# Five more dense steps ahead of an attention wait, and three ahead of the recurrence's wait for its inverted triangles

## The chip, the cores and the metric

The kernel runs on one core of one Trainium2 chip. The metric is the device time of one execution in microseconds (us). Before the change the median of 3 runs is 2222.05 us (2220.85 to 2223.23).

## The reference, cut to what matters

Two transformer blocks, 512 tokens of width 1024, float32. The first block has four mixers side by side, each gated and summed, and then a feed-forward part; one of the mixers is a recurrence over 4 heads of 64 channels. The second block has two layers, each with 12 attention heads, 4 heads that attend to 256 memory tokens, and a feed-forward part; the second layer rotates q and k.

```python
# first block, a recurrence over the tokens
sa = einsum('bhij,bhj->bhi', state, a_t)
state = state * w_t + sa * b_t + v_t * k_t
out_t = einsum('bhij,bhj->bhi', state, r_t)
...
gates = sigmoid(p[..., OFF_G:])            # 4 branches x 1024 columns
merged = sum(gates[:, :, b] * y_b for b in range(4))
x = x + gt1 * (merged @ w_o)
# second block, layer 0 (fox) and layer 1 (dilated, with rotated q and k)
q, k, v, qm = split(xn @ w_in)
mix = attention(q, k, v)                   # 12 heads
mem_out = memory_attention(qm, mn, w_mem_kv)   # 4 heads, 256 keys
h = h + merge_heads(concat(mix, mem_out)) @ w_out
```

## The kernel before, in words

Every engine has its own program, written out by hand in order; they meet at counted semaphores. Each dense product is done as three float32r products (w_hi by h_hi, w_hi by h_lo, w_lo by h_hi), all of them at L1674. A weight "piece" is 128 x 1024; its high part and its low part stand in a ring of 4 slots, filled by GpSimd's queue (`load_high` L491, then a negation L497 and an accumulating load L500 in `load_low`). A slot is loaded again when TensorE has begun the piece after it (`w_used`). A product of 8 blocks is cut into four "steps" of two blocks, six matmuls of 128x512 each (`product_steps`, a generator that yields after each step); a product of 2 blocks is one step. Before its first matmul a product waits until the PSUM bank that it writes is free: `freed[at]` holds the semaphore and the count with which the engine that read the bank's last tile has let it go.

**The recurrence** (TensorE from L2104). The first block's recurrence is solved in 16 chunks of 32 tokens. For it VectorE inverts small triangles in 31 dependent steps (L754, L755); SyncE writes the result to HBM (L436) and reads it back into `tT` in 8 transfers (L443), and TensorE waits for `tT_in` (8 transfers) before chunk 0. In each chunk TensorE has three small groups (L2106 and L2108; L2114; L2118 to L2127), and after each of them it takes one dense step from `beside()`: 52 steps in all, of which 48 fit beside the 16 chunks and 4 are done behind them. The step beside place 0, 1 or 2 of a chunk is called here place 0, 1, 2; slot s is place s % 3 of chunk s // 3. The 52 steps are, in order: 4 products of one step (tiles T0 to T3), then four times a gate product of 4 steps and 4 products of one step (T4, T5 to T8; T9, T10 to T13; T14, ...; T19, ...), then 4 gate products of 4 steps (T24 to T27). The tiles go round 4 banks, so a tile needs the bank of the tile four before it. They are read on VectorE (`gate_steps`, L1163, which counts `gated`) and on ScalarE (`gate` L1428 and `glu_gate` L1436), and these engines take them at turns fixed in their own programs: `step_beside` of VectorE leaves out turns 0, 10, 16, 18, 24, 26, 32, 34; that of ScalarE takes turns 8, 10, 12, 16, 18, 20, 24, 26, 28, 32, 34, 36, 40, 44. Turn u follows the small copies of place u % 3 of chunk u // 3. When the last chunk's output stands (`rec_o`), SyncE starts loads of 2 MB for a modulation and 1 MB of memory tokens. After the recurrence TensorE has the steps left, `project(2, "gate")`, a transposition L2139 that waits for `o_normed`, and VectorE goes on from that transposition (L832).

**The attention** (`attention(layer, ready)` of TensorE). Both layers have 32 units: 8 pairs of heads, first the two memory pairs, by 4 blocks of 128 queries. A unit is `scores` (banks 2 and 3), a maximum and an added mask or bias on VectorE (`top_of`, L925, L927), the exponentials on ScalarE (`exponents`, L1602), the division on VectorE (`divided`, L933, L935), a transposition (`turned`, L1883), a copy (L1610) and the product with the values (`output`, L1897). Beside them TensorE makes the 18 projections q, k, v of the six pairs (`BESIDE_PIECES`, 4 steps each, banks 0 and 1 by turns) and 14 shorter steps of the output product (L1817). `FIRST_STEPS` says how many steps come ahead of `scores(0)` and between it and `scores(1)`; `steps_of(u)` how many come in iteration u; `DONE_AT`, worked out from both, in which iteration each piece is complete, and by that when the other engines take it. Ahead of the first of these steps TensorE waits until banks 2 and 3 are free: bank 2 holds the last projection of the memory queries, which VectorE scales (L862) after it has finished the norm. In layer 0 VectorE takes each q and k out of its bank (`scaled`, L862); in layer 1 ScalarE copies it (`rope_copy`, L1364), SyncE swaps its halves by 4 transfers into the one room `work[:, 4]` (L475; for a piece it waits until the piece before has been taken), and VectorE rotates it three iterations after `DONE_AT` (`rotated`, L869 to L871). A v is scaled by VectorE (L877), turned by TensorE (L1796) and copied (L883).

Of the kernel before, what the change touches and what calls it, by code (L numbers as in the profile page):

```python
# [137 lines left out]

HEAD_PIECES = ["memq0", "memq1"]
BESIDE_PIECES = [f"{name}{pair}" for pair in range(NP) for name in "qkv"]  # L140
FIRST_STEPS = (2, 4)


def steps_of(u):

    return 3 if u < 11 or u % 4 == 1 else 2


def done_at():
# [10 lines left out]
DONE_AT = done_at()  # L160
# [34 lines left out]
def build(nc, A, out):  # L195
# [17 lines left out]
    with ExitStack() as ctx:  # L213
# [48 lines left out]
        def place(sizes, at=0):  # L262

            parts = {}
            for name, shape in sizes:
# [7 lines left out]
                elif len(shape) == 4:  # L273
# [27 lines left out]
                     at=base_at + 7 * T)  # L301
# [215 lines left out]
        def _(dve):  # L517
# [321 lines left out]
            def vector_layer(layer):  # L839
# [24 lines left out]
                def rotated(name):  # L864

                    i, dst = turn(name), (q if name[0] == "q" else kk)[:, int(name[1:]), :]
                    t, u = turn_room(1, i), work[:, 4, :]
                    dve.wait_ge(S("rope_in"), 16 + 64 * (ROPED.index(name) + 1))
                    do(dve.tensor_tensor(u, u, work[:, 3, :], ALU.mult))  # L869
                    do(dve.tensor_tensor(t, t, work[:, 2, :], ALU.mult))  # L870
                    do(dve.tensor_tensor(dst, t, u, ALU.add), "taken")  # L871
# [40 lines left out]
                def top_of(u):  # L912
                    pair, qb, width, at = UNITS[u]
                    need("scores")
                    src, top = banks8[:, 2:4, 0:width], small[:, 33 + u % P_SETS, 0:2]
                    if pair < NP:
                        if u >= P_SETS:
                            dve.wait_ge(S("probs_turned"), 2 * (before + u - P_SETS + 1))
                        if layer == 0:
                            dve.wait_ge(S("forget_in"), 16 * (pair + 2))  # L920
                            bias = forget_bias[pair % 2][:, :, 0:width]
                        else:
                            bias = masks[:, at:at + width].unsqueeze(1).broadcast_to((P, 2, width))
                        pr = probs[u % P_SETS][:, :, 0:width]
                        do(dve.tensor_tensor(pr, src, bias, ALU.add), "scores_read")  # L925
                        src = pr
                    do(dve.tensor_reduce(top, src, AX.X, ALU.max, negate=True), "scores_read")  # L927
# [9 lines left out]
                def beside(u):  # L937

                    if layer == 0:
                        forgotten(u)  # L940
                    for name, at in zip(BESIDE_PIECES, DONE_AT):
                        if u == at + taken_after(name, layer):
                            if name[0] == "v":
                                value_taken(name)
                            elif layer:
                                rotated(name)
                    for name, at in zip(BESIDE_PIECES, DONE_AT):
                        if u == at + 1:
                            if name[0] == "v":
                                value_scaled(name)  # L950
                            elif layer == 0:
                                scaled((q if name[0] == "q" else kk)[:, int(name[1:]), :], HD ** -0.5 if name[0] == "q" else 1.0)
                            else:
                                skip(1)

                top_of(0)
                divided(0)
                for u in range(len(UNITS) + 2):
                    if u + 1 < len(UNITS):
# [320 lines left out]
        def _(act):  # L1280
# [16 lines left out]
            def skip(tiles):  # L1297
                n.next("tile", tiles)
                n.value["bank"] += tiles
# [271 lines left out]
            for layer in range(2):  # L1571
                if layer == 0:
                    high_and_squares(8 * FF_GROUPS, lambda k: mix_gain[:, k:k + 1], lambda k: V("g_final1", k))
                    n.next("squares_total")
                    need("second_square")
                    do(act.activation(work[:, 4, :], work[:, 4, :], ACT.Sqrt, bias=small[:, 38, 0:1], scale=1.0 / D), "rms_ready")
                else:
                    high_and_squares(X_DONE[1] - 8, lambda k: V("g_mix2", 8 + k))
                if layer == 0:
                    need("forget_in_abs")  # L1580
                    f = lambda i: work[0:NH, i, :]
                    do(act.activation(f(3), f(1), ACT.Exp))
                    do(act.activation(f(1), f(3), ACT.Ln, bias=1.0), "forget_log")
                    skip(1 + NMP)
                else:
                    skip(NMP)
                before = len(UNITS) * layer

                def pair_high(pair):
                    need("head_out", QB)  # L1590
                    do(act.activation(g_hi[:, pair, :], ps[6][:], ACT.Copy), "head_hi")

                def exponents(u):
                    pair, qb, width, at = UNITS[u]
                    row = small[:, 33 + u % P_SETS, :]
                    act.wait_ge(S("scores_read"), scores_read(layer, u))
                    if u >= P_SETS:
                        act.wait_ge(S("probs_turned"), 2 * (before + u - P_SETS + 1))
                    for g in range(2):
                        pr = probs[u % P_SETS][:, g, 0:width]  # L1600
                        src = pr if pair < NP else ps[2 + g][:, 0:width]
                        do(act.activation(pr, src, ACT.Exp, bias=row[:, g:g + 1], accum_out=row[:, 4 + g:5 + g]),  # L1602
                           "exped" if g else "act_step")

                def kept(u):
                    width = UNITS[u][2]
                    need("probs_turned", 2)
                    if u >= 2:
                        act.wait_ge(S("head_out"), before + u - 1)
                    do(act.activation(at_m["pt"][:, u % 2, :, 0:width], banks8[:, 4:6, 0:width], ACT.Copy), "probs_kept")  # L1610

                exponents(0)
                for u in range(len(UNITS) + 2):
                    if u >= QB + 1 and (u - 1) % QB == 0:
                        pair_high(PAIRS[(u - 1) // QB - 1])
                    if u + 1 < len(UNITS):
                        exponents(u + 1)
                    for name, at in zip(BESIDE_PIECES, DONE_AT):
                        if u == at + 1:
                            if name[0] == "v" or layer == 0:  # L1620
                                skip(1)
                            else:
                                rope_copy(name)
                    if u < len(UNITS):
                        kept(u)
                skip(8)
                high_and_squares(X_DONE[layer], lambda k: V("g_ffn2", 8 * layer + k))
                for group, width in enumerate(FF2_GROUPS):
                    j0 = sum(FF2_GROUPS[:group])
                    for j in range(width):  # L1630
                        for side, c in ((0, cv_m["cv"]), (1, cv_m["cg"])):
                            skip(1)
                            need("conv_scaled")
                            done = 22 * layer + j0 + j
                            if done >= 2:
                                act.wait_ge(S("conv_used"), done - 1)
                            at = (3 * layer + 2) * 44 + 22 * side + j0 + j
                            do(act.activation(c[:, j % 2, :], cv_m["z"][:, side, :], ACT.Identity, scale=V("cw2", at),  # L1638
                                              bias=V("cb2", 44 * layer + 22 * side + j0 + j)), "conv_first")
                        need("conv_summed", 2)  # L1640
                        do(act.activation(cv_m["sg"][:, j % 2, :], cv_m["cg"][:, j % 2, :], ACT.Silu), "conv_gate")
                    skip(8)
# [4 lines left out]
        def _(pe):  # L1647
# [151 lines left out]
            def attention(layer, ready):  # L1799
# [86 lines left out]
                def output(u):  # L1886
# [11 lines left out]
                                           at_m["pt"][:, u % 2, g, P * b:P * b + P], start=(b == 0), stop=(b == width // P - 1))  # L1898
                    mm.then_inc(S("head_out"), 1)

                for at in (2, 3):
                    pe.wait_ge(S(freed[at][0]), freed[at][1])
                if layer:
                    pe.wait_ge(S("mask_in"), 16)
                steps = beside()
                for _ in range(FIRST_STEPS[0]):
                    next(steps)
                scores(0)
                for _ in range(FIRST_STEPS[1]):
                    next(steps)  # L1910
# [183 lines left out]
                    yield from product_steps(open_piece(), 8, *h, "gate")  # L2094

            steps = beside()
            pe.wait_ge(S("tT_in"), 16 * 8)
            pe.wait_ge(S("bd_used"), 18)
            pe.wait_ge(S("s5_y"), 2)
# [211 lines left out]
```

## Time and profile before

| what | value |
| --- | --- |
| median of 3 runs | 2222.05 us |
| profiled execution, its own time | 2216.38 us |
| its span | 2214.6 us |
| TensorE busy | 2099.2 us, 95% |
| VectorE busy | 1290.1 us, 58% |
| GpSimd busy | 844.8 us, 38% |
| ScalarE busy | 466.4 us, 21% |
| mean granted TensorE clock | 0.978 |

The profile shows the one profiled execution. Times within it count from the start of the span. A matmul's busy time includes its way through the array, so that two matmuls that follow each other overlap; what one of them takes of TensorE is the distance from its start to the next one's. In brackets behind a row stands how long the engine had been idle before it and what ended that wait.

### The profile page before, as it was taken

The page shows a single profiled execution, that of the slowest core. Times are in us where ns is not written, and L with a number is a line of the kernel's source. Part 1 is how long each engine was busy: PE and PEld are TensorE (multiplying, and loading weights), DVE is VectorE, ACT ScalarE, POOL GpSimd, SP SyncE. Part 2 cuts the span into 40 slices and gives each one's busy share as a digit, 9 for nine tenths or more (in the row PEclk, how much of TensorE's full clock was granted, in tenths as well). Part 3 has the DMA queues.
Part 4 walks back from the last instruction along what each step waited for, and adds up shares of the span by engine and source line. Part 5 has one row for each costly group of instructions (what it writes and reads, how often), then busy time and mean ns, then how long its engine had stood idle before and what let it go on. Part 6 is the DMA issues. An engine that isn't in the chain of part 4 may idle for free.

```text
span 2214.6 us, 27273 instructions
## 1 busy us (share of the span) xinstructions
PE 2099.2 (95%) x10722; PEld 1669.6 (75%) x10722; DVE 1290.1 (58%) x1798; ACT 466.4 (21%) x852; POOL 844.8 (38%) x1008
## 2 busy tenths in 40 slices
PE   6999898998899999989999999999899999999996
PEld 4778786676788888867777888888676678888885
DVE  7686664448662342574565763727546757637274
ACT  3013301213210000123333210202233432102011
POOL 1333323233444444433222444444422324444442
PEclk7999999999999999999999999999999999999998
DMA  8978776589998988866665889898776648899885
GB/s 285 206 176 190 146 144 143 115 222 244 247 237 187 194 194 196 191 147 153 128 138 132 189 181 203 192 193 181 173 152 133 131 110 188 189 198 193 193 188 123
DMA packets 124615, 394.40 MB, mean 178 GB/s; under 512 B 26028, under 2 KB 28076, under 8 KB 124232
## 3 DMA queue, kind: packets, MB, share of 16 engines
q0 software_dynamic: 96480, 346.20, 72.5%
q1 hardware_dynamic: 28008, 46.45, 6.6%
q8 instruction: 85, 1.39, 0.3%
q14 instruction: 42, 0.34, 0.0%
HBM read 385.63 MB, written 3.94 MB: 176 GB/s over the span
## 4 chain that ended last, share of the span: by engine, by line
PE 76%; DVE 13%; DMA 7%; issue 1%; ACT 1%; SPq 1%; POOL 1%; DVEq 0%; ACTq 0%
PE ps L1674 65%; DMA w_lo<-in_w 4%; PE ps L1703 2%; PE ps L1870 2%; PE ps L1897 1%; PE ps L1883 1%; DMA arena<-in_ada 1%; DMA w_hi<-in_w 1%; DVE work L754 1%; PE ps L2062 1%; DVE small L927 1%; DVE arena L755 1%; DVE arena L637 1%; DVE arena L925 1%; POOL w_lo L497 1%
## 5 line engine op out<-in xcount | busy, mean ns | idle before, releaser
L1674 PE MATMUL ps<-h_hi,w_hi 128*128 128x512 f32 x1760 | 710.9, 404 | 36.6 <-DVE arena L862 14.4
L1674 PE MATMUL ps<-h_lo,w_hi 128*128 128x512 f32 x1760 | 690.7, 392 | 0.0
L1674 PE MATMUL ps<-h_hi,w_lo 128*128 128x512 f32 x1760 | 690.6, 392 | 0.0
L491 POOL DMA_DIRECT2D w_hi<-in_w x334 | 186.6, 559 | 1166.8 <-PE ps L1674 1032.3
L1674 PEld LDWEIGHTS ps<-h_hi,w_hi 128*128 128x128 f32 x1760 | 333.4, 189 | 129.3 <-issue 25.1
L1674 PEld LDWEIGHTS ps<-h_hi,w_lo 128*128 128x128 f32 x1760 | 333.1, 189 | 71.6
L497 POOL TENSOR_SCALAR w_lo<-w_hi 128x1024 fp32r<-128x1024 f32 (+1 forms) x334 | 360.0, 1078 | 69.5 <-DMA w_hi<-in_w 64.0
L1674 PEld LDWEIGHTS ps<-h_lo,w_hi 128*128 128x128 f32 x1760 | 333.8, 190 | 65.7 <-issue 1.9
L500 POOL DMA_DIRECT2D w_lo<-in_w x334 | 300.5, 900 | 105.8 <-POOL w_lo L497 105.8
L1674 PE MATMUL ps<-g_hi,w_hi 128*128 128x512 f32 (+1 forms) x728 | 286.1, 393 | 8.4 <-DMA w_lo<-in_w 6.1
L1674 PE MATMUL ps<-g_lo,w_hi 128*128 128x512 f32 (+1 forms) x728 | 281.5, 387 | 0.0
L1674 PE MATMUL ps<-g_hi,w_lo 128*128 128x512 f32 (+1 forms) x728 | 281.4, 387 | 0.0
L1674 PEld LDWEIGHTS ps<-g_hi,w_hi 128*128 128x128 f32 x728 | 137.4, 189 | 42.8 <-DMA w_lo<-in_w 10.2
L1674 PEld LDWEIGHTS ps<-g_hi,w_lo 128*128 128x128 f32 x728 | 137.6, 189 | 27.9
L1674 PEld LDWEIGHTS ps<-g_lo,w_hi 128*128 128x128 f32 x728 | 137.7, 189 | 26.5 <-issue 0.2
L1638 ACT ACTIVATE arena<-arena,vec 128x512 f32<-128x512 f32 x88 | 71.8, 816 | 397.7 <-DVE arena L976 394.5
L987 DVE TENSOR_TENSOR x<-ps,x 128x512 f32<-128x512 f32 x48 | 33.2, 691 | 155.1 <-PE ps L1674 142.8
L981 DVE SCALAR_TENSOR_TENSOR arena<-arena,vec 128x511 f32<-128x511 f32 x88 | 114.4, 1300 | 3.1
L976 DVE TENSOR_TENSOR arena<-ps,work 128x512 f32<-128x512 f32 x88 | 60.8, 691 | 94.4 <-PE ps L1674 93.1
L1249 DVE TENSOR_TENSOR arena<-arena 128x512 f32<-128x512 f32 x32 | 52.4, 1638 | 82.8 <-ACT arena L1568 82.8
L1259 DVE SCALAR_TENSOR_TENSOR x<-ps,mod,x 128x512 f32<-128x512 f32 x32 | 24.0, 750 | 110.6 <-PE ps L1674 110.6
L1602 ACT ACTIVATE arena<-arena,small 128x128 f32<-128x128 f32 (+3 forms) x96 | 54.0, 563 | 151.7 <-DVE small L927 127.4
(376 smaller groups left out, 2134.4 us busy)
## 6 DMA issues: line engine op xcount, KB each, us to landing
w_hi<-in_w POOLq DMA_DIRECT2D x318, 512.0 KB, 3.9
w_lo<-in_w POOLq DMA_DIRECT2D x318, 512.0 KB, 5.6
arena<-in_ada SPq DMA_DIRECT2D x40, 512.0 KB, 8.2
w_hi<-in_w POOLq DMA_DIRECT2D x16, 384.0 KB, 3.3
w_lo<-in_w POOLq DMA_DIRECT2D x16, 384.0 KB, 5.0
x<-in_ada SPq DMA_DIRECT2D x8, 512.0 KB, 4.5
arena<-forget_sums SPq DMA_DIRECT2D x6, 512.0 KB
work<-arena SPq DMA_DIRECT2D x48, 64.0 KB, 3.3
```

What stands on the lines that cost most here:

```text
L491: pool.dma_start(w_hi[:, q % SLOTS, 0:n], A["w"][q][:, 0:n]).then_inc(S(f"high_in{q % SLOTS}"), 16)
L497: pool.tensor_scalar(w_lo[:, q % SLOTS, 0:n], w_hi[:, q % SLOTS, 0:n].bitcast(F32), -1.0, 0.0, ALU.mult, ALU.add).then_inc(S("negated"), 1)
L500: pool.dma_start(w_lo[:, q % SLOTS, 0:n], A["w"][q][:, 0:n], accum_op=ALU.add).then_inc(S(f"low_in{q % SLOTS}"), 16)
L976: do(dve.tensor_tensor(cv_m["z"][:, side, :], tile()[:], rstd, ALU.mult), "conv_scaled")
L981: do(dve.scalar_tensor_tensor(dst[:, 1:], z[:, :T - 1], w(1), dst[:, 1:], ALU.mult, ALU.add))
L987: update = lambda k: do(dve.tensor_tensor(x[:, k, :], tile()[:], x[:, k, :], ALU.add), "x_done")
L1249: do(dve.tensor_tensor(s, r, r, ALU.mult), "relu_used")
L1602: do(act.activation(pr, src, ACT.Exp, bias=row[:, g:g + 1], accum_out=row[:, 4 + g:5 + g]), "exped" if g else "act_step")
L1638: do(act.activation(c[:, j % 2, :], cv_m["z"][:, side, :], ACT.Identity, scale=V("cw2", at), bias=V("cb2", 44 * layer + 22 * side + j0 + j ...
L1674: mm = pe.matmul(bank, w[:, slot, cols], a(k), start=(k == 0 and i == 0), stop=(k == blocks - 1 and i == 2))
L1703: mm = pe.matmul(banks[i], w[:, slots[i], cols], a(k), start=(k == 0 and j == 0), stop=(k == blocks - 1 and j == 2))
L1870: mm = pe.matmul(ps[2 + g][:, 0:width], at_m["q"][half(g), pair, P * qb:P * qb + P], keys, start=True, stop=not fox)
```

## The change

The two waits at the attention's start move behind the steps that come before `scores(0)`, and these become seven in place of two; the third step of iterations 13, 17, 21, 25 and 29 goes, so that the sum stays 86. The pieces that are complete at that point (q0 and k0) are taken out of their banks ahead of the first division on VectorE and right after the first exponentials on ScalarE; later pieces are taken in the same place of an iteration as before. In the recurrence three of the 52 steps come ahead of the wait for `tT_in`, and one in place of four is left behind the chunks; the turns of VectorE and ScalarE stay as they are.

```diff
-FIRST_STEPS = (2, 4)
+FIRST_STEPS = (7, 4)
 def steps_of(u):
-    return 3 if u < 11 or u % 4 == 1 else 2
+    return 3 if u < 11 else 2
...
 # VectorE, beside(u)
+                    if u:
+                        evicted(u - 1)
+
+                def evicted(done):
+
                     for name, at in zip(BESIDE_PIECES, DONE_AT):
-                        if u == at + 1:
+                        if at == done:
                             if name[0] == "v":
                                 value_scaled(name)
                             elif layer == 0:
...
                 top_of(0)
+                evicted(-1)
                 divided(0)
...
 # ScalarE
+                def evicted(done):
+                    for name, at in zip(BESIDE_PIECES, DONE_AT):
+                        if at == done:
+                            if name[0] == "v" or layer == 0:
+                                skip(1)
+                            else:
+                                rope_copy(name)
+
                 exponents(0)
+                evicted(-1)
...
-                    for name, at in zip(BESIDE_PIECES, DONE_AT):
-                        if u == at + 1:
-                            if name[0] == "v" or layer == 0:
-                                skip(1)
-                            else:
-                                rope_copy(name)
+                    if u:
+                        evicted(u - 1)
...
 # TensorE, attention
+                steps = beside()
+                for _ in range(FIRST_STEPS[0]):
+                    next(steps)
                 for at in (2, 3):
                     pe.wait_ge(S(freed[at][0]), freed[at][1])
                 if layer:
                     pe.wait_ge(S("mask_in"), 16)
-                steps = beside()
-                for _ in range(FIRST_STEPS[0]):
-                    next(steps)
                 scores(0)
...
 # TensorE, recurrence
             steps = beside()
+            for _ in range(3):
+                next(steps)
             pe.wait_ge(S("tT_in"), 16 * 8)
```

## Rows read from the trace of the kernel before

**Rows 1.** The page: the chain that ended last, shares by engine.
```profile
PE 76%; DVE 13%; DMA 7%; issue 1%; ACT 1%; SPq 1%; POOL 1%; DVEq 0%; ACTq 0%
```
**Rows 2.** TensorE in order of time (start us, us): the three waits concerned.
```profile
358.19 0.48 PE L2106 MATMUL ps<-arena 64*64 64x64 f32 x4 [5.82 <-DMA arena<-pair_inverse]
...
992.93 0.79 PE L1674 MATMUL ps<-h_hi,w_hi 128*128 128x512 f32 x1 [9.22 <-DVE arena L862]
...
1603.10 0.80 PE L1674 MATMUL ps<-h_hi,w_hi 128*128 128x512 f32 x1 [5.21 <-DVE arena L862]
```
**Rows 3.** Pieces of the chain that ended last (start us, us, what).
```profile
359.08 2.86 PE ps L1674 x6
...
368.39 1.59 PE ps L1674 x6
...
549.63 10.49 PE ps L1674 x45
```
**Rows 4.** All engines in order of time, chunks 2 and 3 of the recurrence.
```profile
379.79 0.50 PE L1674 MATMUL ps<-g_hi,w_hi 128*128 128x512 f32 x1
...
380.46 0.60 ACT L1428 ACTIVATE arena<-ps 128x512 f32<-128x512 f32 x1
...
381.90 0.50 PE L1674 MATMUL ps<-g_hi,w_hi 128*128 128x512 f32 x1
...
382.37 0.69 DVE L1163 TENSOR_TENSOR work<-ps,arena 128x512 f32<-128x512 f32 x1
...
383.75 0.50 PE L1674 MATMUL ps<-g_hi,w_hi 128*128 128x512 f32 x1
...
384.20 0.60 ACT L1436 ACTIVATE work<-ps 128x512 f32<-128x512 f32 x1
...
386.57 0.50 PE L1674 MATMUL ps<-g_hi,w_hi 128*128 128x512 f32 x1
...
386.73 0.69 DVE L1169 TENSOR_TENSOR work<-work 128x512 f32<-128x512 f32 x1
```
**Rows 5.** Line L443, issue to landing; then the DMA queues from 353 to 354 us.
```profile
DMA to landing us min/median/max: 3.5/4.8/5.4
...
q0 software_dynamic: 44, 0.18, 99.6%
q1 hardware_dynamic: 5, 0.00, 0.8%
```
**Rows 6.** VectorE and TensorE in order of time, behind the recurrence.
```profile
479.78 4.58 DVE L637 SCALAR_TENSOR_TENSOR arena<-arena,small 128x1024 f32<-128x1024 f32 x3
...
483.33 0.50 PE L1674 MATMUL ps<-h_hi,w_hi 128*128 128x512 f32 x1 [2.76 <-DMA w_lo<-in_w]
...
492.81 1.00 DVE L832 SCALAR_TENSOR_TENSOR arena<-ps,vec,arena 128x256 f32<-128x256 f32 x2 [8.45 <-PE ps L2139]
```
**Rows 7.** In order of time: scores(0) of layer 0, the last unit's turn of layer 0.
```profile
997.38 0.70 PE L1870 MATMUL ps<-arena 64*128 64x256 f32 x4
...
1179.21 1.06 PE L1883 MATMUL ps<-con,arena 128*128 128x128 f32 x8 [1.73 <-ACT arena L1610]
```
**Rows 8.** All engines in order of time, layer 1 from scores(0).
```profile
1607.93 0.70 PE L1870 MATMUL ps<-arena 64*128 64x256 f32 x4
...
1609.55 1.28 ACT L1602 ACT_TABLE_LOAD   x1 [16.33 <-DVE small L927]
...
1617.01 0.60 ACT L1364 ACTIVATE arena<-ps 128x512 f32<-128x512 f32 x1
...
1630.02 0.69 DVE L871 TENSOR_TENSOR arena<-arena,work 128x512 f32<-128x512 f32 x1
...
1636.31 1.23 DVE L869 TENSOR_TENSOR work<-work 128x512 f32<-128x512 f32 x1 [3.14 <-DMA work<-arena]
```
**Rows 9.** TensorE in order of time, layer 1: the two longest waits inside its units.
```profile
1669.84 0.47 PE L1674 MATMUL ps<-h_hi,w_hi 128*128 128x512 f32 x1 [1.76 <-ACT arena L1364]
...
1772.83 0.49 PE L1870 MATMUL ps<-arena 64*128 64x128 f32 x4 [2.72 <-DVE arena L871]
```

## The prediction

> **What bounds the kernel now.** I read the page's chain of waits first: 76% of it is TensorE and 13% VectorE [rows 1], so a microsecond counts where TensorE stands still or where VectorE's chain sets the end. Then TensorE in order of time, for the waits that the change touches: 5.82 us for the triangles, 9.22 us and 5.21 us for the scaled memory queries of layers 0 and 1 [rows 2]. Then the length of a dense step: 10.49 us for 45 matmuls is 0.233 us each, 1.40 us a step; between small groups a step takes 1.59 us, and 2.86 us at the lower clock [rows 3], which the kernel falls to after such a stop (chunk 0 has its first steps so). Last, who reads which bank when: beside the recurrence [rows 4] and in layer 1 [rows 8]. The readers' turns are fixed by the code, so steps that come earlier can only meet banks that are not yet free.
>
> All sums below are made in the profiled execution (2216.38 us, span 2214.6); the median of the runs shown is 5.67 us above it, and I carry differences over to the median.
>
> **Layer 0.** TensorE is idle 9.22 us from 983.71 [rows 2]. Seven steps are 42 matmuls, 9.8 us, to 993.5; the queries are scaled by 992.9, so the wait is gone. The steps' banks are those of long finished feed-forward tiles. scores(0), at 997.38 before [rows 7], stands at 993.5: 3.9 us sooner, and five more steps are behind it. The steps that go from iterations 13, 17 and 21 then save 3 x 1.4 = 4.2 us, since nothing in layer 0 waits there. Those of 25 and 29 save nothing: from unit 26 on VectorE and ScalarE set the pace (the last turn waits 1.73 us for ScalarE, [rows 7]). Taking q0 and k0 ahead of divided(0) costs VectorE 2 x 0.7 us under ScalarE's table load and exponentials. Layer 0: -8.1 us, between -9.5 (some of the last units shorten too) and -6.
>
> **Layer 1.** The wait is 5.21 us [rows 2]; seven steps from 1597.89 end at 1607.7, and scores(0) was at 1607.93 [rows 8]: -0.3 us, with five steps more done. Iterations 13, 17, 21: -4.2. The waits inside the units of before (1.76 [rows 9] is the longest; all of them 3.6) go or move: -3.6. The tail loses the 2.72 us wait for k5 [rows 9], which is rotated one iteration sooner, but its VectorE loop 25 then holds rotation, scaling and pair together; I take -2.0. Against these stand four new holds:
> - v0 needs q0's bank one step (1.6 us) after scores(0). ScalarE copies it behind its table load and both exponentials: 1609.55 + 1.28, two exponentials with their sums 1.2, a copy of 0.60 (length, [rows 8]) is 1612.65; TensorE is ready 0.65 + 1.6 us after scores(0) (1607.93), at 1610.2: 2.5 us.
> - q0 and k0 are both rotated in iteration 2, through one swap room. k0's swap starts when q0 is taken: 1630.71 to 1636.31, 5.6 us, in which VectorE stands [rows 8]. Before, an iteration lay between them. VectorE's loop 2 becomes 0.8 + 0.7 (maximum) + 2.2 (q0) + 5.6 + 2.2 (k0) + 0.7 (v0) + 0.9 (division) = 13.1 us; turned(3) is due one iteration (5.9) and 2.3 us after the loop's scores, at 8.2. Hold 4.9, and 4.0 if the swap takes what its quicker ones do; I take 4.2.
> - k2 waits for v1's scaling behind k1's rotation (1.2), k3 for v2's behind pair and k2 (2.5), turned(14) behind k3 (1.1), by the same kind of sum and of the size of the 1.76 of [rows 9]: 4.8 together.
> - The clock: after stops of 2.5 and 4.2 us I expect the lower one for a few steps, 1.3 us each (2.86 against 1.59): 2.6.
>
> Layer 1: -0.3 - 4.2 - 3.6 - 2.0 + 2.5 + 4.2 + 4.8 + 2.6 = +4.0 us. Bounds: -2 (no slow clock, the last three holds hidden) and +8.
>
> **The recurrence's start.** The three steps (4.2 us with their start) fit into the 5.82 us [rows 2]: T0 to T2 go to banks that sigmoids freed long before, and their weights lie in the ring. But the first one also counts `w_used`, on which GpSimd issues one high load and one accumulating low load beside the read-back of the triangles, where before it waited for chunk 0. From 353 to 354 us the weights' queue had 99.6% of the engines and the read-back 5 packets [rows 5]; its transfers took 3.5 to 5.4 us, the last one 3.7. I take the longest for the last: 1.7 us late; bounds 0 (the small packets get through) and 3. The Trainium skill, "DMA: Bandwidth & Descriptors", Queues, rings and completion order, says that each DMA engine goes round the queues that have work, whole packet by whole packet; read so, the read-back would yield a turn for every weight packet, and the late landing would be nearer my upper end, 3 us, the whole sum 1.3 us higher. The lower clock of chunk 0 (two steps at 2.86, 2.5 us) is shorter or gone: -1.5, between 0 and -2.8.
>
> **The holds inside the recurrence.** After the change step n runs in slot n - 3, while the readers keep their turns. Going through the 28 tiles, each against the reader of the tile four before, ten slots ask for a bank in the very place in which it is let go: slots 1, 7, 25 (T4, T7, T19, for VectorE in place 1), 9, 33 (T9, T24, VectorE, place 0), 17 (T14, VectorE, place 2), 8, 32 (T8, T23, ScalarE, place 2), 16 (T13, ScalarE, place 1), 24 (T18, ScalarE, place 0). Before, each had three slots to spare. The price of each is the reader's end plus 0.05 less the dense step's start [rows 4]: VectorE place 0, 382.37 + 0.69 + 0.05 - 381.90 = 1.21; place 1 has the same distances, 1.21; place 2, 386.73 + 0.69 + 0.05 - 386.57 = 0.90; ScalarE place 2, 380.46 + 0.60 + 0.05 - 379.79 = 1.32; place 1, 384.20 + 0.65 - 383.75 = 1.10; place 0 alike, 1.10. Sum 3 x 1.21 + 2 x 1.21 + 0.90 + 2 x 1.32 + 1.10 + 1.10 = 11.8 us. In the loop TensorE has no idle time, and what is queued behind a held step is the chain itself, so all of it counts; the readers' turns hang on that chain and move with it. Bounds 9 and 13.
>
> **Behind the recurrence.** Its end E is 483.33 - 2.76 less the 48 matmuls of two pieces (11.0): 469.6. TensorE then had 4 + 8 steps, the 2.76 us weight wait and a slow spell, and VectorE could start its chain (L832) at 492.81, E + 23.2; it had been free since 484.36, E + 14.8 [rows 6]. From there VectorE's chain, not TensorE, leads on. With one step left TensorE is through at E + 1.4 + 11.0 + 2.1 = 14.5, if the low part of the second piece is there; it is now issued ahead of the flood of modulation loads that delayed it. So L832 starts at E + 14.9: -8.3 us, at least -4.4 (only the three steps).
>
> The recurrence: +1.7 - 1.5 + 11.8 - 8.3 = +3.7 us, between -2 and +9.
>
> **Sum.** -8.1 + 4.0 + 3.7 = -0.4 us: 2221.7 us against 2222.05. Three gains that are large by themselves are paid back by holds that they make.
>
> **Rivals.**
> - The holds of the recurrence don't come (I misread whose bank is asked for, or they lie under something else). For it: the loop has slack on VectorE and ScalarE; against it: the rows' starts and ends. Then -0.4 - 11.8 = -12.2, 2210 us.
> - Layer 1 comes off lightly: the swap of k0 is quick or the following units take up its delay. Then layer 1 is at its lower bound, -2 in place of +4.0: -6.4, 2215.6 us.
> - The other side: the clock falls on the holds. In slots 7, 8, 9 TensorE is held 1.2, 1.3 and 1.2 us within some 9 us, again in 16 and 17, 24 and 25, 32 and 33. A 5.82 us stop brings the lower clock for sure; if a cluster does so too, two steps take 2.86 in place of 1.59, 2.5 us, at up to four places: with three of them -0.4 + 7.5 = +7.1, 2229 us. It decides from two clusters on. Against it: the units of layer 1 with their 1.76 us hold go on with a first matmul of 0.47 us [rows 9], against 0.80 after the long stops [rows 2].
> - The change is what it says; that it does nothing is no rival here.
>
> **How the numbers follow.** About 0.2% (4.4 us) is what a measurement of this kernel can tell from no change. My own forecast (within 4.4 us of 2222.05) has 0.42, with a range of its own of 2217.5 to 2226.5; no holds in the recurrence 0.14; layer 1 light 0.18 (together faster 0.32); clock on the holds, or triangles and swaps at their upper ends, 0.26. The range for 8 in 10 leaves out the far half of the first rival and the end of the last: 2212 to 2231.
>
> **What would show it.** The changed kernel's TensorE waits: none at the head of layer 0; in layer 1 about 2.5 us after scores(0) for ScalarE's L1364 and about 4 us ahead of the fourth L1883 for VectorE's L935, with a wait of VectorE's L869 for its transfer of over 5 us; ten waits of 0.9 to 1.3 us at L1674 in the recurrence with L1163, L1428 and L1436 behind them; the first L2106 at about 360; L832 some 15 us behind the end of chunk 15. The recurrence's 16 chunks should take about 122 us in place of 111. If those ten waits are missing, the forecast fails towards 2210; if PEclk is low inside the recurrence, towards 2229.

## The result, and the profile after

The changed kernel took 2236.45 us in the median of 20 runs (2219.43 to 2244.64), the one before 2221.81 us in the median of 20 (2216.50 to 2225.89). The ratio, which is estimated apart from the two medians, is 1.0055, 95% interval 1.0042 to 1.0067: 12 us slower, between 9 and 15 (the medians differ by 14.6). I had forecast 2221.7 us and no change; the time lies outside my range.

The profiled execution of the changed kernel took 2219.43 us and is the fastest of its 20 runs. The profile of before (2216.38 us) lies 5 us below its median too. So the two profiles differ by 3.1 us of span where the medians differ by 14.6, and the profile alone would mislead. The same kernel profiled once more (e1 below) took 2231.06 us, and both are read here.

The spans and clocks of after and, second, of its repetition e1:

```profile
core 0: 2217.7 us, clock 0.983
```

```profile
core 0: 2229.2 us, clock 0.979
```

A stop is here any wait of TensorE, and a hold one for a PSUM bank or a result that another engine has not yet let go. TensorE in order of time in after (start us, us, line, [idle before it <- what ended it]), the places that the prediction named:

```profile
356.63 0.33 PE L2119 MATMUL ps<-arena 64*64 64x64 f32 x4 [2.57 <-DMA arena<-pair_inverse]
360.30 0.47 PE L1685 MATMUL ps<-h_hi,w_hi 128*128 128x512 f32 x1 [1.23 <-DVE work L1169]
375.05 0.50 PE L1685 MATMUL ps<-g_hi,w_hi 128*128 128x512 f32 x1 [1.14 <-DVE work L1169]
379.20 0.71 PE L1685 MATMUL ps<-g_hi,w_hi 128*128 128x512 f32 x1 [1.26 <-ACT arena L1434]
384.10 0.47 PE L1685 MATMUL ps<-h_hi,w_hi 128*128 128x512 f32 x1 [1.23 <-DVE work L1169]
400.58 0.50 PE L1685 MATMUL ps<-g_hi,w_hi 128*128 128x512 f32 x1 [1.03 <-ACT arena L1434]
...
998.03 0.70 PE L1881 MATMUL ps<-arena 64*128 64x256 f32 x4 [1.13 <-DVE arena L862]
...
1609.13 0.47 PE L1685 MATMUL ps<-h_hi,w_hi 128*128 128x512 f32 x1 [2.56 <-ACT arena L1370]
1636.98 0.83 PE L1894 MATMUL ps<-con,arena 128*128 128x128 f32 x4 [3.42 <-DVE arena L935]
1654.20 0.47 PE L1685 MATMUL ps<-h_hi,w_hi 128*128 128x512 f32 x1 [2.98 <-DVE arena L877]
1682.98 0.56 PE L1685 MATMUL ps<-h_hi,w_hi 128*128 128x512 f32 x1 [4.32 <-DVE arena L877]
```

The first row answers to the 5.82 us of [rows 2], 998.03 to the 9.22 us, and the last four lie where there was the 5.21 us. The five rows behind the first are the first half of ten such holds; the ten together are 11.6 us, where 11.8 were forecast. (The lines moved: L1674 of before is L1685, L2106 is L2119, L1870 is L1881, L1883 is L1894, L1817 is L1828.)

For the comparison of many kernels I use four stretches, each between two TensorE instructions that every kernel has: **S**, from the issue of the store of the inverses (L436) to the first matmul on the triangles; **A to B**, from there to TensorE's last wait of over 1.2 us for `h_lo` at the end of the mixer (970.11 in before); **B to C**, on to the first matmul behind layer 0's attention that waits for `g_lo` (L1817; 1184.20 in before); **D to E**, from the wait for `g_lo` at the end of layer 0 (1556.10 in before) to the same L1817 in layer 1 (1798.07). Each number is the difference of two starts.

| kernel | S | A to B | B to C | D to E |
| --- | --- | --- | --- | --- |
| before | 11.83 | 611.92 | 214.09 | 241.97 |
| after | 12.65 | 617.14 | 206.98 | 249.92 |
| e1, after again | 16.51 | 619.01 | 206.95 | 253.83 |
| e2, recurrence only | 15.34 | 620.04 | 214.99 | 242.77 |
| e3, both attentions | 10.57 | 615.83 | 206.95 | 256.09 |
| e4, recurrence, readers earlier | 14.66 | 606.96 | 214.92 | 244.04 |
| e5, layer 0 only | 12.23 | 617.62 | 206.97 | 245.59 |
| e6, layer 1 only | 11.03 | 615.98 | 214.12 | 257.76 |
| e7, layer 1, k0 later | 11.05 | 615.58 | 214.64 | 252.16 |
| e8, and value's bank first | 10.94 | 616.31 | 214.12 | 241.96 |
| e9, e4 with weights held back | 11.57 | 603.78 | 215.10 | 244.79 |
| e10, all, mended | 12.89 | 605.48 | 208.18 | 242.28 |
| e11, e10 with weights held back | 10.86 | 604.43 | 208.49 | 241.55 |
| e12, e11, layer 1 as before | 11.80 | 604.48 | 206.95 | 244.33 |

A stretch that a kernel left alone scatters by up to 2 us in S, 6 us between A and B, 1 us between B and C, and 4 us between D and E. Before has the shortest of these from A to B and from D to E (the others that left them alone have 615.6 to 617.6 and 242.8 to 245.6), so a difference against its row alone overstates a loss there. The parts below are told apart by timed runs, and the stretches say where.

### The profile page after: what moved, and what is told of

The parts are those of the page before. It is cut to its first block, busy times and chain, and to the rows that moved or that the text cites. A ratio compares the mean times of both kernels' runs of the same rounds, so it can differ in the third digit from the quotient of the medians.

```text
span 2217.7 us, 27273 instructions
## 1 busy us (share of the span) xinstructions
PE 2094.7 (94%) x10722; PEld 1665.7 (75%) x10722; DVE 1283.2 (58%) x1798; ACT 466.7 (21%) x852; POOL 846.5 (38%) x1008
## 4 chain that ended last, share of the span: by engine, by line
PE 75%; DVE 12%; DMA 8%; issue 2%; ACT 1%; POOL 1%; SPq 1%; DVEq 0%; ACTq 0%
PE ps L1685 64%; DMA w_lo<-in_w 4%; PE ps L1714 2%; DMA w_hi<-in_w 2%; PE ps L1881 2%; PE ps L1908 2%; PE ps L1894 1%; DMA arena<-in_ada 1%; DVE work L754 1%; PE ps L2073 1%; DVE small L927 1%; POOL w_lo L497 1%; DVE arena L925 1%; DVE arena L755 1%; DVE work L1169 0%
## 5 line engine op out<-in xcount | busy, mean ns | idle before, releaser
L1685 PE MATMUL ps<-h_hi,w_hi 128*128 128x512 f32 x1760 | 709.3, 403 | 34.4 <-DVE arena L877 7.8
L1685 PE MATMUL ps<-h_hi,w_lo 128*128 128x512 f32 x1760 | 689.8, 392 | 0.0
L1685 PE MATMUL ps<-h_lo,w_hi 128*128 128x512 f32 x1760 | 689.6, 392 | 0.0
L1685 PEld LDWEIGHTS ps<-h_hi,w_hi 128*128 128x128 f32 x1760 | 332.2, 189 | 128.6 <-issue 39.6
L1685 PEld LDWEIGHTS ps<-h_hi,w_lo 128*128 128x128 f32 x1760 | 332.4, 189 | 71.4
L1685 PEld LDWEIGHTS ps<-h_lo,w_hi 128*128 128x128 f32 x1760 | 332.7, 189 | 65.1 <-issue 1.9
L1685 PE MATMUL ps<-g_hi,w_hi 128*128 128x512 f32 (+1 forms) x728 | 284.7, 391 | 13.2 <-DMA w_lo<-in_w 6.2
L1685 PE MATMUL ps<-g_hi,w_lo 128*128 128x512 f32 (+1 forms) x728 | 281.3, 386 | 0.0
L1685 PE MATMUL ps<-g_lo,w_hi 128*128 128x512 f32 (+1 forms) x728 | 281.2, 386 | 0.0
L1685 PEld LDWEIGHTS ps<-g_hi,w_hi 128*128 128x128 f32 x728 | 137.6, 189 | 45.6 <-DMA w_lo<-in_w 8.7
L1685 PEld LDWEIGHTS ps<-g_hi,w_lo 128*128 128x128 f32 x728 | 137.7, 189 | 27.7
L1685 PEld LDWEIGHTS ps<-g_lo,w_hi 128*128 128x128 f32 x728 | 137.8, 189 | 26.6 <-issue 0.2
```

Source lines behind the costliest of these rows:

```text
L1685: mm = pe.matmul(bank, w[:, slot, cols], a(k), start=(k == 0 and i == 0), stop=(k == blocks - 1 and i == 2))
```

## The experiments

The theory after the result: the forecast missed where holds of TensorE make the clock fall, above all in layer 1. The rivals: the profile's +3 us is the truth and the rest chance, or one of the parts holds a cost that isn't a hold. As the runs below show, the holds are the cost, but in the kernel as a whole it is their own length and not the clock that makes the difference.

**e1: the changed kernel once more.** No edit.

> The changed kernel once more, for a second profile. The profiled execution of 2219.43 us was the fastest of 20 (median 2236.45) and had TensorE's mean granted clock at 0.983, where the others had 0.973 to 0.981. Theory A (the clock falls on the holds): the median lies 12 to 16 us above before, and a profile of a typical execution shows periods of the lower clock inside the recurrence and in layer 1, right after the holds, and none of them there in before. Theory B (the chip or the run was disturbed, the change is worth what the profile shows, +3 to +5 us): the median lies within 5 us of before.

Measured: 2237.03 us (2231.06 to 2246.75), ratio 1.0072 [1.0046, 1.0097]. The slower time is the kernel's own; the profiled execution of after was a lucky one (of 26 executions the next fastest took 2226.02 us). In e1 the stop ahead of the triangles is back, although three steps stand in front of it, and TensorE goes on at half its clock. The first wait of the recurrence in e1:

```profile
360.16 0.48 PE L2119 MATMUL ps<-arena 64*64 64x64 f32 x4 [6.43 <-DMA arena<-pair_inverse]
```

and the windows behind it (from:to, length, busy time and instructions of PE, PEld, DVE, ACT and POOL, then PEclk, the DMA share, GB/s) of e1 and of after:

```profile
358.50:368.50 10.00, 7.11 (x26) 4.65 (x26) 1.12 (x3) 0.44 (x2) 1.62 (x2) 0.50 0.08 16
```

```profile
357.00:367.00 10.00, 8.77 (x64) 6.10 (x64) 3.80 (x10) 1.10 (x5) 2.52 (x3) 1.00 0.46 95
```

26 matmul instructions against 64 (the first 1.7 us of e1's window still belong to the stop): the granted clock is 0.50 (1.2 GHz) after the 6.43 us stop and 1.00 (2.4 GHz) after one of 2.57 us.

Whether the clock makes the difference in the whole can be read from TensorE's busy time. The page of e1:

```profile
PE 2100.7 (94%) x10722; PEld 1669.7 (75%) x10722; DVE 1289.1 (58%) x1798; ACT 466.4 (21%) x852; POOL 845.3 (38%) x1008
```

Behind a stop at the lower clock the same work takes more busy time (the windows from D to E below have 222.8 us at 0.99 and 230.2 at 0.95); a hold makes idle time, the span less the busy time. Against before (busy 2099.2 of 2214.6 us) e1 has 1.5 us more of busy time and 13.1 us more of idle time (128.5 against 115.4). The timed runs agree: the mean granted clock over the 20 runs of after is 0.977, and over the 29 of before in e1's group it is 0.977 too. The change takes away long stops of before and sets others in their place, and on the whole the clock stands where it stood.

**e2: the recurrence's part alone.** The attention of both layers is as before.

```diff
-FIRST_STEPS = (7, 4)
+EARLY = (False, False)
+FIRST_STEPS = [(7, 4) if early else (2, 4) for early in EARLY]
...                                  # steps_of, evicted and the waits go by EARLY, here as before
```

> Only the recurrence's part: three steps ahead of the wait for the triangles, both attention layers as before. The profile of after puts this part at +6.0 us up to the head of layer 0. Theory A: +6 us and 1 to 3 falls of the clock more, +6 to +12. Theory B: +4 to +6. If the recurrence costs nothing, its holds are hidden and the loss is all in layer 1.

Measured: 2230.12 us against 2221.38 (ratio 1.0034 [1.0018, 1.0051]), +7.6 us by the ratio.

**e3: the attention's part alone.** The other way round:

```diff
             steps = beside()
-            for _ in range(3):
-                next(steps)
             pe.wait_ge(S("tT_in"), 16 * 8)
```

> Only the attention's part, both layers; the recurrence as before. The profile of after puts layer 0 at -7.1 and layer 1 at +8.0 us: together +1. Theory A: +1 to +8 us, since layer 1's stops of 2.6 to 4.3 us bring the lower clock in most executions. Theory B: 0 to +2.

Measured: 2226.0 us, ratio 1.0020 [1.0004, 1.0037], +4.4 us. Both parts cost, the recurrence and the attention.

**e4: are the ten holds the recurrence's cost?** The kernel is e2, but VectorE and ScalarE begin three slots further in their lists, so that their turns go with TensorE's steps again.

```diff
-                steps, turn = all_beside(), [0]      # VectorE
+                steps, turn = all_beside(), [3]
+                for u in range(1, 3):
+                    next(steps)
-            steps, turn = beside(), [0]              # ScalarE
+            steps, turn = beside(), [3]
```

> The recurrence's part as in the run with that part alone, but VectorE and ScalarE take every tile three turns earlier too (VectorE does the first two of its turns ahead of chunk 0). If the ten holds of 0.9 to 1.3 us are the cost, they are gone, and the time is 11 to 12 us below that of the run without this (and below before by 4 to 9: three steps in the wait, the transposition sooner). If the cost is the late read-back of the triangles or the weights' loads, it stays where it was, +4 to +6 us.

Measured: 2215.16 us, ratio 0.9966 [0.9951, 0.9981], -7.6 us against before and 15 below e2. From the triangles to the end of the recurrence, at about 480 us, no wait of over 0.8 us for a bank is left, and A to B is 13.1 us shorter than in e2: the 11.6 us of holds and a little more. But S stays long. All of TensorE's waits of over 0.8 us in e4 from 350 us until behind the chunks:

```profile
358.31 0.48 PE L2131 MATMUL ps<-arena 64*64 64x64 f32 x4 [4.58 <-DMA arena<-pair_inverse]
483.84 0.50 PE L1690 MATMUL ps<-h_hi,w_hi 128*128 128x512 f32 x1 [0.99 <-DMA w_lo<-in_w]
```

**e5: layer 0's attention alone**, and **e6: layer 1's alone**, nothing in the recurrence.

```diff
+EARLY = (True, False)      # e5; (False, True) in e6: which layer has its seven steps early
```

> Only layer 0's attention has its early steps; the recurrence and layer 1 are as before. Stage theory: the stretch of layer 0 was 7.1 us shorter in the changed kernel's trace (I had forecast 8.1), and a stretch without a hold of over 1.2 us gives the clock no new reason to fall, so the whole arrives in the median: -7 us, between -4 and -9, about 2214.5. Rival (the time goes by the clock alone, and any part of the change lowers it): within 3 us of before or slower.

> Only layer 1's attention has its early steps. Stage theory: +8.0 us as between the two traces, and up to 4 us more for the clock behind holds of 2.6, 3.4, 3.0 and 4.3 us: +8 to +14 us. With both attention layers +4.4 us was measured, which less -7 for layer 0 is +11.4. Rival (the parts don't add up, layer 1 pays only together with what layer 0 moves): within 4 us of before.

Measured: e5 2215.78 us against 2220.75, ratio 0.9981 [0.9968, 0.9993], -4.2 us; e6 2238.11 us, ratio 1.0071 [1.0058, 1.0085], +15.8 us. Layer 1 is where the forecast broke: it was to cost 4.0 us. The two together make +11.6 where e3 had +4.4; the intervals (e3 +1 to +8, the sum +6 to +17) meet at their edges, and I have no cause for the rest. So the size of layer 1's cost is not settled: it is 15.8 us measured alone and 8.6 us as e3 less e5, and between D and E the four kernels with it (after, e1, e3, e6) have 254.4 us in the mean against 243.9 of the six that left the layer alone, 10.5 us more. All three lie above the forecast's +4.0 and its upper bound of 8.

In e6 TensorE's waits in layer 1 stand in the same places as in after, and two of the three shown are longer:

```profile
1643.52 1.11 PE L1897 MATMUL ps<-con,arena 128*128 128x128 f32 x4 [3.42 <-DVE arena L936]
1664.23 0.77 PE L1688 MATMUL ps<-h_hi,w_hi 128*128 128x512 f32 x1 [3.95 <-DVE arena L878]
1696.17 0.77 PE L1688 MATMUL ps<-h_hi,w_hi 128*128 128x512 f32 x1 [4.95 <-DVE arena L878]
```

and the windows behind each, of e6 and then of after:

```profile
1643.50:1649.50 6.00, 5.99 (x16) 4.45 (x16) 1.91 (x5) 2.33 (x6) 0.00 (x0) 0.51 0.56 117
1664.20:1670.20 6.00, 5.97 (x21) 3.84 (x22) 1.48 (x4) 0.00 (x0) 2.51 (x3) 0.53 0.53 109
1696.20:1702.20 6.00, 6.00 (x19) 3.44 (x20) 1.75 (x4) 0.00 (x0) 2.51 (x3) 0.63 0.50 116
```

```profile
1637.00:1643.00 6.00, 6.00 (x34) 4.31 (x35) 2.95 (x7) 2.66 (x7) 0.00 (x0) 1.00 0.57 120
1654.20:1660.20 6.00, 6.00 (x36) 4.52 (x37) 2.40 (x7) 2.17 (x6) 2.51 (x3) 1.00 0.58 119
1683.00:1690.00 7.00, 7.00 (x31) 4.58 (x31) 3.20 (x5) 0.00 (x0) 2.51 (x3) 0.76 0.64 139
```

Behind the stops in these three places the clock fell all three times in e6, and once in part in after. What VectorE did ahead of the 3.95 us shows why the wait is longer than the 1.2 us that I had worked out. VectorE in order of time in e6:

```profile
1657.70 0.69 DVE L911 TENSOR_TENSOR g_lo<-ps,g_hi 128x512 fp32r<-128x512 f32 x1
1661.21 0.69 DVE L870 TENSOR_TENSOR work<-work 128x512 f32<-128x512 f32 x1 [2.82 <-DMA work<-arena]
1661.94 0.69 DVE L871 TENSOR_TENSOR arena<-arena,work 128x512 f32<-128x512 f32 x1
1662.66 0.69 DVE L872 TENSOR_TENSOR arena<-arena,work 128x512 f32<-128x512 f32 x1
1663.39 0.69 DVE L878 TENSOR_TENSOR arena<-ps,work 128x512 f32<-128x512 f32 x1
```

L878, which empties the value's bank, stands behind the rotation of k1 (L870 to L872), and that waits 2.82 us for its swap: k1's swap can start only when q1 has left the one room, and q1 is rotated just one iteration before. I had counted the rotation and not its wait for the transfer.

**e7 and e8: the mend of layer 1.** The kernel e7 is e6 with k0 rotated (and v0 taken) one iteration later; e8 is e7 with the value's bank emptied ahead of the rotation.

```diff
 def taken_after(name, layer):                      # e7
+    if layer and name in ("k0", "v0"):
+        return 4 if name == "k0" else 3
...
+                    if layer and u:                # e8, VectorE, ahead of the rotations
+                        evicted(u - 1)
```

> As layer 1 only, but k0 is rotated, and v0 taken, one iteration later, so that q0 and k0 no longer pass the one swap room in the same iteration of VectorE. Theory (swap room): the 3.42 us wait ahead of the fourth L1894 goes, and 3.4 to 5 us (with the clock behind it) of layer 1's loss with it, the waits for L877 (3.0 and 4.3 us) stay: +5 to +9 us against before. Rival (VectorE's work in layer 1 sets the pace, the wait only moves to the next unit): no more than 1 us better than layer 1 only.

> As the one with k0 later, and in each iteration of layer 1 VectorE empties the value's bank ahead of the rotation that is due, not behind it. Theory (the bank waits for L877 are VectorE's order, one rotation of 2.2 us and the wait in front of it): the waits of 3.0 and 4.3 us shrink to under 1 and to some 2 us, 4 to 5 us less than the kernel with k0 later alone: 0 to +4 us against before. Rival (VectorE is full there, the waits come back at the scores or the turning): no more than 1 us better than the kernel with k0 later.

Measured against 2220.75: e7 2228.27 us, ratio 1.0031 [1.0016, 1.0047], some 9 us better than e6; e8 2219.16 us, ratio 0.9992 [0.9980, 1.0004], 9 us better again. In e7 the 3.42 us wait is gone and those for the value's bank are 4.52 and 4.55 us; in e8 these too are gone, the 2.56 us for q0's copy stays, and waits of 1.23 and 1.46 us for a division (L938) are new. Where in e6 the clock had fallen, e8 has this:

```profile
1664.20:1670.20 6.00, 6.00 (x35) 4.37 (x34) 2.76 (x6) 1.70 (x4) 1.24 (x2) 1.00 0.85 175
```

The first edit gained more than its 3.4 us of waiting (D to E is 5.6 us shorter, the median 9.8, known to about 4 us), the second 9.1 us for waits of 9.1 less the 2.7 us that are new, and 10.2 between D and E. Of what these two profiles gain between D and E, 2.2 and 6.2 us are idle time and 3.4 and 4.0 us TensorE's busy time, as the lower clock behind the stops goes with them; the mean granted clock of the timed runs rises from 0.976 (e6) to 0.978 and 0.979. VectorE was not full; its order was the cost.

**e9: why are the triangles late?** To e4 one wait is added: the high load of the piece that the first moved step sets free is issued by GpSimd behind the read-back.

```diff
+FIRST_BEHIND = 45
...
                     pool.wait_ge(S("w_used"), q - SLOTS + 1)
+                if q == FIRST_BEHIND:
+                    pool.wait_ge(S("tT_in"), 16 * 8)
```

> The recurrence part with VectorE's and ScalarE's turns three slots earlier, as e4, and beside it GpSimd issues the high load that the first moved step sets free only when the read-back of the triangles has landed. Theory (the weights delay the read-back): from the issue of the inverse's store to the first matmul on the triangles it takes 11.3 us, as in the kernels whose steps stand behind the wait (10.6 to 12.2), and not 14.7 as in e4; the stop shrinks to 1 to 2 us, 3 to 4 us less than e4: 2211 to 2212.5, about -10 us against before. Rival (the read-back is late for another reason, or the weights held back are then missed in the first chunks): within 1 us of e4, or slower than it.

Measured: 2212.35 us against 2223.2 in its group, ratio 0.9949 [0.9932, 0.9966]. S is 11.57 us (e11 10.86, e12 11.80), as in the kernels whose steps stand behind the wait (mean 11.3), where the five with the load in front of it have 14.4 in the mean (12.65 to 16.51). The issue and its wait, GpSimd in e9:

```profile
358.96 0.55 POOL L495 DMA_DIRECT2D w_hi<-in_w  x1 [8.14 <-DMA arena<-pair_inverse]
```

and TensorE's stop there:

```profile
358.47 0.33 PE L2134 MATMUL ps<-arena 64*64 64x64 f32 x4 [1.49 <-DMA arena<-pair_inverse]
```

The two groups of S do not overlap, so the loads of the freed piece beside the read-back are what delays it (the wait holds back the high load and all that GpSimd issues behind it; which of them matters is not told apart). What that is worth in the median stays unclear: the intervals of e4 and e9 overlap, and e11 against e10 shows nothing.

**e10 to e12: the mended kernels.** e10 has e4's readers, layer 0 as changed and e8's layer 1; e11 adds e9's wait; e12 is e11 with layer 1 as before. Their edits are those above.

> The whole change with two mends: the readers' turns in the recurrence three slots earlier, and in layer 1 k0 one iteration later and each value's bank emptied ahead of the rotation. If the parts add up: -7.6 (recurrence, e4) -4.2 (layer 0, e5) -1.6 (layer 1, e8) = -13.4 us, 2208. Rival (a gain in one part is lost in another, as the attention's two parts measured 7 us less together than the sum of each): -6 us or less.

> As e10, with the weights held back behind the triangles as in e9. Theory: 3 to 4 us below e10, -17 us against before, 2204.5. Rival: as e10.

> As e11, but layer 1's attention as in the kernel before. Theory (mended, layer 1 gains next to nothing from its early steps): within 3 us of e11, 1.6 us slower if e8 holds. Rival (layer 1 is still better left alone): over 3 us faster than e11.

Measured against 2223.2 us: e10 2204.03 us, ratio 0.9918 [0.9897, 0.9939]; e11 2204.15 us, 0.9916 [0.9898, 0.9934]; e12 2207.79 us, 0.9933 [0.9916, 0.9950]. The idea of the change is worth about 18 us once the readers' order fits it; e10 and e11 are faster than both kernels. That is a little more than the 13.4 us to which the parts e4, e5 and e8 add up. Here the clock does take part: its mean over the timed runs is 0.983 in e10 and e11 and 0.977 in before; how much of the 18 us that is was not separated. Between e11 and e12 the medians differ by 3.6 us, with intervals that overlap.

## Why the prediction was wrong, step by step

**Layer 1 (forecast +4.0, bounds -2 and +8; measured alone +15.8, by e3 less e5 +8.6).** This is the step that failed. Its holds were put too low, and its gains in part too high.
- The waits for v1's and v2's scaling, put at 1.2 and 2.5 us "by the same kind of sum": 2.98 and 4.32 in after, 3.95 and 4.95 in e6, so 3.6 and 5.2 us too little. I had seen that k0's swap must wait for q0 and gave it 5.6 us from [rows 8], but left the same wait out for k1 and k2. Before the change v1 was scaled in q1's iteration, ahead of k1's swap; seven early steps shifted it into k1's. The holds for q0's copy (2.5, measured 2.56) and for turned(3) (4.2, measured 3.42) were about right. The one ahead of turned(14) (1.1) did not come; in its place are two that the sum did not have, 1.11 us at 1716.98 and 1.13 us at 1738.28, ahead of turned(15) and turned(19), units with the full width of eight transpositions.
- The idle time as a whole. The windows from D to E, of after, e1, e3 and e6, one line each:

```profile
1551.92:1801.84 249.92, 222.75 (x1247) 160.28 (x1247) 144.64 (x237) 87.84 (x199) 70.24 (x84) 0.99 0.60 130
```

```profile
1557.63:1811.46 253.83, 225.86 (x1246) 162.61 (x1246) 146.91 (x237) 87.78 (x199) 69.61 (x84) 0.97 0.59 128
```

```profile
1551.67:1807.76 256.09, 228.51 (x1246) 164.16 (x1246) 145.23 (x237) 87.82 (x199) 69.98 (x84) 0.96 0.58 127
```

```profile
1557.77:1815.53 257.76, 230.22 (x1246) 165.03 (x1246) 146.82 (x237) 87.84 (x199) 69.98 (x84) 0.95 0.58 126
```

and of before:

```profile
1556.10:1798.07 241.97, 224.21 (x1247) 162.29 (x1247) 148.22 (x237) 87.84 (x199) 69.36 (x84) 0.98 0.62 134
```

The length less PE's busy time is what TensorE stands idle: 17.8 us in before (17.8 to 19.5 in the six kernels that left layer 1 alone), and 27.2, 28.0, 27.6 and 27.5 us in the four with the early steps. So the holds cost some 9 us net in each of them, nearly the same every time, where my sum without its clock term has 1.4. Against before's 17.8 that is 8 to 9 us more than forecast: the waits for v1 and v2 are 3.6 us of it in after and 5.2 in e6, the two holds in place of one 1.1; the one for turned(3) came out 0.8 shorter, and the remaining 3 to 4 us I can't assign to a term.
- The clock, put at 2.6 us. All the rest of the spread is busy time, 222.8 to 230.2 us, and goes with the clock, 0.99 down to 0.95. The six kernels that left layer 1 alone have 224.2 to 226.1 us, 225.4 in the mean; against that this term lies between -3 and +5 us from execution to execution, and at +1.5 us in the mean of the four. That it was too small is not shown; in e6 it was. In layer 1 the stops reach 2.6 to 5.0 us, and behind these the clock may fall or not.

**The recurrence (forecast +3.7, measured +7.6, interval +4 to +11).** The mechanism was right; two terms were off, the triangles and the clock of chunk 0.
- Ten holds: 11.8 forecast, 11.6 in the trace, in the ten slots named, each within 0.1 us. e4 takes them away and gains the 13 us between A and B. The 16 chunks, from the first L2119 to the last instruction of the last chunk, took 120.7 us (122 forecast).
- L832 at 493.25 stands 16.0 us behind the end of chunk 15 (477.28), as in e1, where before it was 24.7 (492.81 less 468.09): -8.7, forecast -8.3.
- The triangles: forecast 1.7 us late, bounds 0 and 3; measured 3.1 in the mean (14.4 less 11.3), 5.2 in e1. My value was taken from transfers that had no fresh piece beside them. In e1 the last of the eight landings took longest:

```profile
DMA to landing us min/median/max: 4.5/5.4/7.8
```

against 5.4 us at most in [rows 5] and in after. The Trainium skill ("DMA: Bandwidth & Descriptors", Queues, rings and completion order) says that each DMA engine takes its queues in turn, one packet of each; read so I had named 3 us. The measured mean of 3.1 us agrees with that and not with the 1.7 that I took; the turns themselves no trace here shows.
- The clock of chunk 0: forecast 1.5 us shorter. With the read-back late the stop was still 6.43 us in e1, and the clock low behind it; only in after was it gone.
- The clock inside the loop: I gave the rival in which it falls on the pairs of holds part of 0.26. It happened at the first cluster (slots 7 to 9) alone: in after behind the stops at 375.05 and 379.20, in e2 behind those of the same slots (0.55 from 387 to 394 us), in e1 not at all; from 383 to 477 us after has 1.00. The window of after behind slot 8's hold:

```profile
379.20:382.70 3.50, 3.50 (x14) 2.32 (x14) 0.10 (x1) 0.00 (x0) 0.00 (x0) 0.52 0.00 0
```

What it cost is the way from slot 8's step to slot 16's: 19.9 us in e1, 21.4 in after, 22.3 in e2. So, at one cluster in four, this is a term of 0, 1.5 and 2.4 us in the three, not the 7.5 of the rival.

**Layer 0 (forecast -8.1; measured -4.2, interval -7.1 to -1.6; the stretch B to C -7.2, between the means 207.4 and 214.6).** About right in the trace; the timed interval lies above the forecast. I said that no wait would be left at its head; 1.13 us is, since in after a VectorE instruction in the chain ahead of the queries took 1.81 us (L888) in place of 0.47, so that scores(0) came 3.0 us sooner and not 3.9. That is no accident of one execution: the instruction of L888 takes 1.77 to 1.81 us in six of the seven profiles with layer 0's steps early (in e10, the seventh, the instruction behind it takes 1.46 us in place of 0.41), and 0.47 in all seven without them, although the change leaves its code alone. Why is open.

**The whole.** -8.1 + 4.0 + 3.7 was to be nothing. With the parts as timed it is -4.2 + 15.8 + 7.6 = +19, and 12 to 16 us were measured for the whole; with 8.6 us for layer 1 it would be 12. The gap is what e3 left open.

## What to carry to other kernels

When work moves forward in the queue of one engine, its readers must move with it: in the recurrence the same three steps cost 7.6 us with the readers where they were and gained 7.6 with them moved. Look for single rooms that transfers pass through: two items in neighbouring iterations serialize on them, and whatever stands behind such a wait in an engine's queue, even a copy that needs nothing of it, is held too; put the copy that frees a bank first. A stop of TensorE of 3 to 5 us can cost more than its length, as the clock may fall behind it (e6 to e8: 19 us in the median for 9.6 us of waits); but weigh also the stops that the change takes away. Take a profile twice before reading a difference of a few microseconds from it, and compare idle and busy time apart.

## What was not expected of the hardware

The time of one and the same kernel varies with the granted clock by more than most edits change it: the 20 runs of after have 0.983 at 2219.43 us, 0.979 at 2227.11, and 0.973 at 2239.19 and 2239.62. The runs of after spread over 25 us. Those of before spread over 9 us in the 20 beside them, but over 14 to 19 us in the groups beside the experiments, so that a wider spread by the change is not shown. The Trainium skill ("TensorE: Matmul & The Clock Gate", Part 1: The HAM clock gate) says that the number of slow matmuls differs from run to run of the same kernel, as the monitor's watch is not tied to the kernel's start. The stops of 3.42 us at 1636.98 in after and at 1643.52 in e6, with granted clocks of 1.00 and 0.51 behind them, are in keeping with it; that this is their cause no run here shows. Nor is the lower clock kept to long stops: in after it is 0.52 behind the hold of 1.26 us at 379.20.
